# Holding back the last gate and up blocks of a feed-forward stage for all tiles but the first

## The diff under test

The gate and up units of the last two blocks (20 and 21) are issued at their old place for the first tile alone. For tile 1 (and 2) they are issued behind the down units of the tile before, in front of this tile's own down units. In the stage (1,1) the units of tile 2 stand in front of the down units of tile 3, the first half of it. The norm of the tile before begins with its squares; its `N1` and the rest are now woven in from the fifth unit on, that is, behind the four moved units and one down unit.

```diff
@@ tile_by_tile
     out = of_tile(tiles[0])
     for before, ti in zip(tiles, tiles[1:]):
-        out += ahead(of_tile(ti), last(before), 2)
+        units = of_tile(ti)
+        out += ahead(units, last(before), 5 if units[0][0] == "FA" else 2)
     return out
@@ ffn_units
             ms = ms[HEAD[f, h]:]
+        late = ms[-2:] if g == len(GROUPS) - 1 else []
         for m in ms:
             for ti in range(nt):
-                out += [("FA", f, h, g, m, ti), ("FU", f, h, g, m, ti)]
+                if not (ti > 0 and m in late):
+                    out += [("FA", f, h, g, m, ti), ("FU", f, h, g, m, ti)]
         m0 += G
         fb = lambda ti: [("FB", f, h, g, dc, ti) for dc in range(8)]
         if g == len(GROUPS) - 1:
-            out += tile_by_tile(fb, last, end or range(nt))
+            hidden = lambda ti: [(k, f, h, g, m, ti) for m in late for k in ("FA", "FU")] if 0 < ti < nt else []
+            whole = lambda ti: hidden(2 if end and ti == nt else ti) + fb(ti)
+            out += tile_by_tile(whole, last, end or range(nt))
         else:
             out += tile_by_tile(fb, lambda ti: [], range(nt))
```

## The computation

```python
def _swiglu(x, w_up, w_down):
    gate, up = jnp.split(x @ w_up, 2, axis=-1)
    return (jax.nn.silu(gate) * up) @ w_down

def _layer(x, ...):                       # D_MODEL 1024, D_FF 2816, one layer
    x = x + 0.5 * _swiglu(_rms(x, g_ffn1), w_ffn1_in, w_ffn1_out)
    mix, new_state = _mixer(_rms(x, g_mix), ...)   # SSD and gated linear attention, chunked
    x = x + mix
    x = x + 0.5 * _swiglu(_rms(x, g_ffn2), w_ffn2_in, w_ffn2_out)
    return x, new_state
# y = _rms(x, g_final)
```

## The kernel as it stood

| | |
|---|---|
| time, three runs | 1434.47, 1437.77, 1512.12 us (median 1437.77) |
| the profiled execution: its own time, its span | 1435.08 us, 1433.5 us |
| spans of the cores | 1424.6 to 1433.5 us |
| TensorE matmul busy | 1356.6 us, 95% of the span |
| VectorE, ScalarE, GpSimd busy | 857.9, 539.7, 379.2 us |
| share of TensorE in the chain that ended last | 81% |

### Its profile

The page is one execution under the profiler, slowest core; times in us unless marked ns, Lnnn a source line. Parts: engine busy times, 40 slices in busy tenths (PEclk is TensorE's granted clock), DMA queues, the critical chain, the costliest instruction groups (busy, mean ns, idle before and its releaser), DMA issues.

```text
span 1433.5 us, 25240 instructions; the slowest of 8 cores (1424.6 to 1433.5 us)
## 1 busy us (share of the span) xinstructions
PE 1356.6 (95%) x7717; PEld 721.6 (50%) x7789; DVE 857.9 (60%) x1613; ACT 539.7 (38%) x1263; POOL 379.2 (26%) x512
## 2 busy tenths in 40 slices
PE   4999999899989899999889988999999999999996
PEld 1344444344456566665445433444444565665664
DVE  1544454547669667776845655767677554454656
ACT  3301001468533233335667644333423442103025
POOL 1000010201334344443610343445444220100002
PEclk9999999899999999999999999999999999999998
DMA  8953543376788777685466782766674443635533
GB/s 191 225 91 68 76 73 62 56 168 151 166 186 236 179 118 124 116 136 96 87 150 160 179 160 56 151 137 123 114 147 93 72 67 56 120 63 89 103 66 134
DMA packets 107953, 173.60 MB, mean 121 GB/s; under 512 B 26392, under 2 KB 63280, under 8 KB 107824
## 3 DMA queue, kind: packets, MB, share of 16 engines
q0 software_dynamic: 26784, 86.16, 38.6%
q1 hardware_dynamic: 81040, 85.84, 21.0%
HBM read 219.95 MB, written 38.16 MB: 180 GB/s over the span
## 4 chain that ended last, share of the span: by engine, by line
PE 81%; DVE 7%; issue 4%; DMA 4%; ACT 2%; POOL 1%; SPq 1%; DVEq 0%; ACTq 0%; POOLq 0%
PE pd L932 80%; DMA b_x<-xT 2%; DVE b_xn L1453 2%; DVE b_buf L1453 1%; DMA b_buf<-st_gla 1%; DMA b_qkb<-qkb_t 1%; DVE b_x L1453 1%; ACT b_buf L1196 1%; DVE b_gT L1453 1%; PE pd L1143 1%; PE pd L1080 0%; SPq L1983 0%; DVE b_xdt L1450 0%; ACT b_rstd L1196 0%; DVE b_buf L1530 0%
## 5 line engine op out<-in xcount | busy, mean ns | idle before, releaser
L932 PE MATMUL pd<-b_xn,b_ring 128*128 128x384 bf16 (+3 forms) x4003 | 782.4, 352 | 32.1 <-DVE b_xn L1453 23.7
L932 PEld LDWEIGHTS pd<-b_xn,b_ring 128*128 128x128 bf16 (+1 forms) x4040 | 394.9, 99 | 389.7 <-issue 63.7
L932 PE MATMUL pd<-b_gT,b_ring 128*128 128x384 bf16 (+2 forms) x1784 | 332.2, 343 | 2.0 <-DVE b_x L1453 0.7
L1196 ACT ACTIVATE b_buf<-pd 128x384 f32<-128x384 f32 (+1 forms) x268 | 143.8, 538 | 505.4 <-PE pd L932 448.3
L1453 DVE SCALAR_TENSOR_TENSOR b_buf<-b_buf,pd 128x384 f32<-128x384 f32 (+1 forms) x220 | 133.5, 607 | 296.3 <-ACT b_buf L1196 296.2
L1725 POOL DMA_DIRECT2D b_ring<-wst x186 | 104.5, 562 | 676.3 <-PE pd L932 627.7
L932 PEld LDWEIGHTS pd<-b_gT,b_ring 128*128 128x128 bf16 x1800 | 172.9, 98 | 147.0 <-issue 3.2
L1453 DVE SCALAR_TENSOR_TENSOR b_x<-pd,b_x 128x384 f32<-128x384 f32 (+2 forms) x328 | 191.0, 596 | 77.2 <-PE pd L932 76.2
L1450 DVE TENSOR_TENSOR b_gT<-b_buf,pd 128x384 bf16<-128x384 f32 (+1 forms) x220 | 133.3, 606 | 41.0 <-PE pd L932 33.6
L932 PE MATMUL pd<-b_ring,b_xn 128*128 128x512 bf16 x394 | 95.1, 387 | 2.7 <-DVE b_x L1453 1.7
L1453 DVE SCALAR_TENSOR_TENSOR b_xn<-b_x,b_pv,b_rstd 128x384 bf16<-128x384 f32 (+1 forms) x92 | 74.7, 835 | 24.6 <-ACT b_rstd L1196 24.5
(11 more groups left out here) (156 smaller groups left out, 1075.5 us busy)
## 6 DMA issues: line engine op xcount, KB each, us to landing
b_ring<-wst POOLq DMA_DIRECT2D x120, 512.0 KB, 7.0
b_ring<-wst POOLq DMA_DIRECT2D x32, 384.0 KB, 6.2
b_ring<-wst POOLq DMA_DIRECT2D x32, 320.0 KB, 5.4
b_bca<-acum_t SPq DMA_DIRECT2D x17, 512.0 KB, 8.9
zg_t<-b_buf SPq DMA_DIRECT2D x28, 256.0 KB, 4.3
b_qkb<-qkb_t SPq DMA_DIRECT2D x17, 384.0 KB, 7.4
b_x<-xT SPq DMA_DIRECT2D x3, 1536.0 KB, 14.3
b_xc<-xc_t SPq DMA_DIRECT2D x17, 256.0 KB, 5.8
```

Source lines behind the costliest of these rows:

```text
L932: return e.matmul(out, lhsT=lhsT, rhs=rhs, start=start, stop=stop)
L1196: return e.activation(out=out, in_=in_, func=func, **kw)
```

## A guess before measuring

The prediction took TensorE, busy for 95% of the span, as the bound. It summed +8 (new waits), -5 (removed waits) and 0 to 1 (weights) to about 3 us over 1436 us: 1439 us, range 1429 to 1449.

## Timing with the edit

Run time went up by 1.8%.

The changed kernel took 1460.55 us (median of four runs, 1459.27 to 1460.79) against 1436.28 us before. The ratio is 1.0176 with a 95% interval of 1.0163 to 1.0189, so it is 1.8% slower, about 25 us.

What follows compares the result with a forecast made beforehand.

Steps and rivals of the forecast that it cites:

- Where it would wait: Down products directly behind their own tile's last up unit, waiting for the gated product: ten places (2, 3, 2, 3 by stage).
- How long, the step that failed: At each place TensorE stands 0.9 us, about 1.05 us for 512-wide tiles; +7 to +9 us after cover by recurrence.
- The recurrence as cover: Recurrence work on TensorE was to cover perhaps two or three of the ten waits for the gated product.
- The clock: All matmuls and transfers stay, so only TensorE's waits can change; a clock fall was named only for gaps left by late weights.
- its unlikely case: Late weights in four stages, clock falling in those gaps: some 1470 us; slower by over 2% had chance 0.02.
- What is removed: Final norm's sum-of-squares waits: 2.0 us last stage, about 1 us second; VectorE catching up, 1 to 3 us; together -4 to -6 us.
- a share of 1 to 3 us: Near the end, VectorE catches up under the moved units, which may give 1 to 3 us.
- the wait at the first boundary: Tile 0's norm matmuls stand as far from the stage end as before, so the 2.16 us wait and shorter ones stay.
- The ring: Two blocks' weight places come free late, 6 to 8 us before the next stage; loads take 7.0 us: at most 1 us shows.

## Review

### Why the prediction was wrong

The prediction was 1439 us, at most 1449 us; the kernel took 1460.55 us. The main cause of the 25 us over the kernel before is that each tile's down products now follow its own last up unit, so that TensorE stands until ScalarE and VectorE have made the gated product: 20.5 us at ten places. With the third tile's units alone held back to the place directly ahead of its own down products, the kernel took 1444.62 us (0.64% more than before); with the same units held back by one tile less, so that the second tile's down products came between, it took 1434.07 us (0.14% less).

- **Where it would wait.** The prediction named ten places, two, three, two and three in the four stages. All ten are in the trace.
- **How long, the step that failed.** The prediction took 0.9 us for each, the latency of the gated product alone, and +7 to +9 us in all. Four of the five places in the stages without recurrence showed 0.81 to 0.94 us, the fifth 3.06 us, and all ten together 20.5 us. It had looked at VectorE's product and at no other engine's queue. At the longest wait the moved gate's activation stood on ScalarE behind a step of the recurrence (1.6 us), the eight squares of the previous tile's norm (3.41 us) and a table load (1.28 us); it began 6.3 us late and TensorE stood for 6.19 us. At the wait of 3.06 us the squares themselves were late, because VectorE delivered `x` between scalings of another tile's norm, and the load came on top. Squares that were done when the gate came cost nothing: the wait was 0.81 us. With the moved units put ahead of the squares in the list (at the longest wait the step of the recurrence then was out of the way too), the ten waits were 13.5 us instead of 20.5 us and the ratio to before fell from 1.0176 to 1.0112.
- **The recurrence as cover.** The prediction let recurrence work cover two or three places. It did the opposite: in the two stages with it the waits were 1.65, 3.18, 6.19, 2.59 and 0.26 us, as its steps on ScalarE and VectorE came in front of the activation or the product (at 2.59 us ScalarE had first stood 3.72 us for GpSimd). Only the last of the five was shorter than the plain latency.
- **The clock.** The prediction held that only TensorE's waits can change, and had the clock only in its unlikely case. But the matmuls themselves became longer: behind waits of 2.59, 3.06, 3.18 and 6.19 us the granted clock was 0.63, 0.55, 0.62 and 0.57 over 3.5 to 4.4 us. Over the whole profile it was 0.974 instead of 0.980 on the slowest core. The span times one minus the clock, an estimate of what the lower level costs, is 37.9 us against 28.7 us, so up to 9 us came from here, a part of them already counted as wait.
- **What is removed.** Forecast -4 to -6 us. The waits for `x` went from 4.8 to 0.3 us and those for the final norm's squares from 3.7 to 1.3 us, 6.9 us together, a little more than forecast. The place was partly another: 4.5 us of it are waits for `x` at the end of the second stage and just behind it, for which the prediction had about 1 us and a share of 1 to 3 us. They went where TensorE now stands 6.19 us ahead of the third tile's down products, time in which VectorE catches up; that one was traded for the other is likely, but no run shows it. That the wait at the first boundary would stay was right too (4.6 us before, 4.9 us after in five pieces).
- **The ring.** Forecast at most 1 us at a boundary, and as the strongest way to the slower side. One wait of 0.7 us for a weight was seen. The time ended well above the forecast without it.

The account is thus 20.5 us of new waits, 6.9 us of old ones gone and up to 9 us of clock, at most 22.6 of the 25 us. The rest is not assigned to places. A comparison of two profiled executions with the same 7789 matmul records bears the two parts out: against the kernel that took 1434.07 us, the changed one has 16.9 us more in which TensorE is idle (89.1 against 72.2 us) and 9.4 us more in which it is busy with the same matmuls (1370.0 against 1360.6 us). Why both tiles moved together lose more (1.76%) than the sum of each alone (0.53% and 0.64%) is explained only in part, by the two places of the first tile and by longer waits in the first stage with recurrence; no run took it apart further. Nor does any run take the additional table loads away alone.

### What to carry to other kernels

Before putting filler work into a gap, ask what the filler's own consumer is: work whose result has to go through ScalarE and VectorE must not stand directly ahead of the matmuls that read it, and in this kernel one other tile's down products between them were enough. When a unit is moved in a list that all engines follow, follow it on each engine: TensorE's order looked harmless here, while ScalarE had, at the worst place, a step of the recurrence, eight squares and a table load in front of the unit, and at another place squares that VectorE held up. A price per place should be read at the busiest of the places, and long waits have an echo: behind the one of 3.06 us, 3.64 us of matmuls at a clock of 0.55 lost another 1.6 us.

### What was not expected of the hardware

The granted clock did not fall in the wait of 3.06 us (1.00) but in the 3.64 us behind it (0.55), when TensorE was busy again; so that slow stretch lies entirely on work. It was the same at the wait of 3.18 us (1.00, then 0.62 over 4.44 us), while within the wait of 6.19 us its mean was already 0.70. Behind waits of 1.65 us here, and of 2.01 us in the kernel with the moved units ahead of the squares, five matmuls took the usual 0.97 us. A table load between two kinds of activation took 1.28 us with no further gap: the squares end at 694.90 us, the load stands from 694.91 to 696.19 us, and the activation starts at 696.21 us.
